# Next stage's loads, token tiles and a rotary table moved ahead of the barriers; context attention on three score slots and one accumulator

**Profiler page.** One profiled execution on the slowest core, in us unless ns is written; L12 is line 12 of the kernel. 1 busy time (PEld: TensorE's weight loads), 2 busy tenths in 40 slices (PEclk: granted clock), 3 DMA queues, 4 the chain that ended last, 5 costly groups with the idle time before them and its releaser, 6 DMA issues.

```text
span 3084.5 us, 48947 instructions; the slowest of 8 cores (3062.2 to 3084.5 us)
## 1 busy us (share of the span) xinstructions
PE 2685.3 (87%) x15511; PEld 1451.0 (47%) x15677; DVE 1824.8 (59%) x3086; ACT 1695.1 (55%) x2345; POOL 866.2 (28%) x859
## 2 busy tenths in 40 slices
PE   3587999989999997889988999999676999667999
PEld 3343333336666663434434666666333444343444
DVE  5565222258947934768876973882345881455872
ACT  1365999926625613679973652660364650483540
POOL 1222000014424424453331551550101441201540
PEclk9798999999999998999999999999888999888999
DMA  8501532025675566012231666556912555613665
GB/s 165 68 2 24 85 46 39 1 28 69 74 84 66 69 67 55 1 30 40 40 55 17 75 75 76 72 62 73 199 33 34 77 65 57 67 30 42 78 71 92
DMA packets 383106, 185.21 MB, mean 60 GB/s; under 512 B 192184, under 2 KB 376456, under 8 KB 382856
## 3 DMA queue, kind: packets, MB, share of 16 engines
q0 software_dynamic: 365056, 151.01, 41.9%
q1 hardware_dynamic: 17800, 31.06, 3.0%
HBM read 317.31 MB, written 15.73 MB: 108 GB/s over the span
## 4 chain that ended last, share of the span: by engine, by line
PE 51%; DVE 18%; issue 13%; ACT 11%; DMA 4%; POOL 2%; SPq 1%; DVEq 1%; ACTq 0%; another core or an unknown queue 0%; POOLq 0%
PE psall L848 40%; DVE zt L1497 7%; ACT PT L1141 6%; PE psall L922 3%; PE psall L992 2%; PE psall L1010 2%; DVE rl L1426 2%; DVE rl L1442 2%; DMA xst<-xs 1%; DVE QA L1447 1%; PE psall L934 1%; DVE zt L1499 1%; DMA ring<-w_in_even 1%; PE psall L1028 1%; DMA ys<-xst 1%
## 5 line engine op out<-in xcount | busy, mean ns | idle before, releaser
L848 PE MATMUL psall<-h,ring 128*128 128x343 bf16 (+2 forms) x5604 | 923.8, 327 | 22.5 <-ACT h L1175 16.4
L848 PEld LDWEIGHTS psall<-h,ring 128*128 128x128 bf16 x5632 | 548.3, 97 | 398.9 <-issue 28.6
L1184 ACT ACTIVATE zt<-psall,cwT 128x342 f32<-128x342 f32 (+1 forms) x704 | 471.6, 670 | 390.1 <-PE psall L848 237.0
L1141 ACT ACTIVATE PT<-psall,negB 128x1536 bf16<-128x1536 f32 (+1 forms) x464 | 590.4, 1347 | 45.0 <-PE psall L992 36.2
L1617 POOL TENSOR_TENSOR actT<-zt,zt 128x342 bf16<-128x342 f32 (+1 forms) x352 | 353.2, 1003 | 486.1 <-ACT zt L1191 362.2
L1499 DVE SCALAR_TENSOR_TENSOR zt<-psall,cwT,zt 128x342 f32<-128x342 f32 (+1 forms) x704 | 434.9, 618 | 75.7 <-DVE zt L1497 3.2
L848 PE MATMUL psall<-actT,ring 128*128 128x341 bf16 (+2 forms) x2802 | 465.6, 327 | 12.1 <-POOL actT L1617 7.6
L1497 DVE SCALAR_TENSOR_TENSOR zt<-psall,cwT,zt 128x342 f32<-128x342 f32 (+1 forms) x704 | 430.6, 612 | 48.5 <-ACT zt L1184 42.4
L848 PEld LDWEIGHTS psall<-actT,ring 128*128 128x128 bf16 x2816 | 274.6, 98 | 198.1 <-issue 15.1
L1010 PE MATMUL psall<-PT,VA 128*128 128x512 bf16 (+3 forms) x1419 | 330.1, 344 | 43.0 <-DVE QA L1447 22.6
L1503 DVE SCALAR_TENSOR_TENSOR xT<-psall,modT,xT 128x342 f32<-128x342 f32 (+1 forms) x128 | 79.0, 617 | 358.9 <-PE psall L848 358.9
(11 more groups left out here) (180 smaller groups left out, 2561.5 us busy)
## 6 DMA issues: line engine op xcount, KB each, us to landing
ring<-w_up POOLq DMA_DIRECT2D x132, 512.0 KB, 7.9
ring<-w_down POOLq DMA_DIRECT2D x48, 704.0 KB, 8.3
ring<-w_mod POOLq DMA_DIRECT2D x24, 1024.0 KB, 8.8
xst<-xs SPq DMA_DIRECT2D x16, 512.0 KB, 7.8
ys<-xst SPq DMA_DIRECT2D x16, 512.0 KB, 5.4
ring<-w_in_even POOLq DMA_DIRECT2D x4, 1024.0 KB, 17.5
ring<-w_in_odd POOLq DMA_DIRECT2D x32, 128.0 KB, 11.4
ring<-w_out_odd POOLq DMA_DIRECT2D x16, 256.0 KB, 6.8
```

The costliest lines, as they stand in the source:

```text
L848: last = mm(out, lhsT=l, rhs=r, start=(i == 0), stop=(i == len(pairs) - 1))
L1141: ac(out=b["PT"][s["x"] % 4][:, lo:hi], in_=score_banks(st, s["p"], lo, hi), func=AF.Exp, bias=negB[:, st.L:st.L + 1], scale=0.125).then_i ...
L1184: ac(out=b["zt"][s["x"] % 7][:, 0:ln], in_=bank5(s["m"])[:, first:first + ln], func=AF.Identity, bias=cwT[:, st.L, 3, jc:jc + 1], scale=cw ...
```

**Starting point.**

- median of 3 runs: 3177.93 us (3080.7, 3177.93, 3197.02)
- profiled execution, its own time: 3086.44 us
- its span (slowest core): 3084.5 us, cores 3062.2 to 3084.5
- granted clock, mean of each core: 0.953 to 0.957
- busy: PE, VectorE, ScalarE, GpSimd: 87%, 59%, 55%, 28%
- DMA: 185.21 MB, mean 60 GB/s

**Computes.**

```python
for layer in range(2):
    mod_c, mod_s = modulation(c_ctx, ...), modulation(c, ...)
    hc, hs = adaln(xc, mod_c[0], mod_c[1]), adaln(xs, mod_s[0], mod_s[1])
    # layer 0: 8 heads (2 KV) dense attention beside a chunked gating MLP, one output projection
    # layer 1: 16 heads (4 KV), window of +-128, a learned sink logit per head
    # context reads context only: q (b,256,h,64), no rotary; latent reads own keys + all context keys
    xc, xs = xc + mod_c[2] * out_c, xs + mod_s[2] * out_s
    xc = xc + mod_c[5] * conv_ffn(adaln(xc, mod_c[3], mod_c[4]), w_up, conv_w, conv_b, w_down)
    xs = xs + mod_s[5] * conv_ffn(adaln(xs, ...), ...)

def attend(q, k, v, mask=None, sink=None):
    s = einsum('bqhgd,bkhd->bhgqk', q, k) * 64 ** -0.5
    p = softmax(concat([s, sink], -1))[..., :-1] if sink is not None else softmax(s)
    return einsum('bhgqk,bkhd->bqhgd', p, v)
```

**Modification.** The projection weights of a stage enter the load list right after the FFN weights of the stage before, so that the first three of them can be issued during its last down products (two during the setup, for the first stage). The cosine table (ten VectorE operations) is computed in nine parts between the first token tiles and a tenth after the last, instead of all behind them. The first four context token tiles are loaded into buffers over the rotary tables, issued before the latent result is stored. The ones of VA are written ahead of the stage's first loads. In the context attentions, the eight PSUM banks are three score slots and one accumulator instead of two and two, and the value products run three groups behind instead of two.

```diff
--- before.py
+++ after.py
@@ -223,15 +223,17 @@
         tb = [o.tile("m8", 4, (("a_lx" if h == 0 else "d_lx"), n)) for h in range(2)]
         o.add("loadx", n=n, grp=grp, t=t, tb=tb)
 
-    o.add("rope", dst="S", i=0)
+    o.add("rope", dst="S", i=0, part=None)
     for b in range(4):
         for t in range(3 * b, 3 * b + 3):
             loadx("S", t)
+            if t < 9:
+                o.add("rope", dst="C", i=1, part=t)
         mod(0, b, first_mods[b])
     o.add("modfin", L=0, j0=8, n=o.count["mod"] - 1)
     for t in range(12, 16):
         loadx("S", t)
-    o.add("rope", dst="C", i=1)
+    o.add("rope", dst="C", i=1, part=9)
     o.add("consts")
     o.add("bar", n=o.num("bar"))
 
@@ -362,6 +364,15 @@
             if next(active[0], "end") == "end":
                 active.pop(0)
 
+    def proj_loads(st):
+        st.lkv = o.load("col", st=st, c0=st.KOFF, w=st.WKV)
+        st.lu = o.load("col", st=st, c0=768, w=512) if st.even else None
+        st.lvb = o.load("col", st=st, c0=1280, w=512) if st.even else None
+        st.lq = [o.load("q", st=st, m=m) for m in range(st.NQC // 4)]
+        st.hold = None if st.even or not st.S else o.load("hold", st=st)
+
+    stages = [Stage(grp, L) for grp in ("S", "P") for L in range(2)]
+    proj_loads(stages[0])
     for grp in ("S", "P"):
         T = TS if grp == "S" else TP
         if grp == "P":
@@ -369,25 +380,23 @@
                 loadx(grp, t)
             o.add("bar", n=o.num("bar"))
         for L in range(2):
-            st = Stage(grp, L)
+            st = stages.pop(0)
             S = st.S
             o.add("begin", st=st)
             st.last, st.lastk, st.bias = {}, {}, {}
-            lkv = o.load("col", st=st, c0=st.KOFF, w=st.WKV)
-            lu = o.load("col", st=st, c0=768, w=512) if st.even else None
-            lvb = o.load("col", st=st, c0=1280, w=512) if st.even else None
-            lq = [o.load("q", st=st, m=m) for m in range(st.NQC // 4)]
-            st.hold = None if st.even or not S else o.load("hold", st=st)
+            lkv, lu, lvb, lq = st.lkv, st.lu, st.lvb, st.lq
             ml1 = [o.load("mod", L=l, blk=b) for l, b in latent_mods(st)]
             wout = [o.load("wout", st=st, cb=cb) for cb in range(2)]
             nsb = 2 if S else 1
             ffn = [{"u": [o.load("up", st=st, u=u) for u in range(FC // 2)], "d": [o.load("down", st=st, co=co) for co in range(KC)]} for _ in range(nsb)]
+            if stages:
+                proj_loads(stages[0])
+            o.add("vones", st=st)
             o.need(st.hold or lq[-1], ahead=0)
             st.ada0 = o.count.get("ada", 0)
             o.add("shift", st=st)
             for _ in ada(st, 0):
                 pass
-            o.add("vones", st=st)
             gens = []
             for blk in range(st.nblk):
                 part = []
@@ -443,7 +452,7 @@
                             units.append(dict(c=c, hf=hf, q0=rg * 512, nq=512, groups=groups_latent(st, rg)))
                     else:
                         units.append(dict(c=c, hf=hf, q0=0, nq=1024, groups=[groups_context(i) for i in range(2)]))
-            lag = 3 if S else 2
+            lag = 3
             done_units = {}
             pend = []
             ml1 = list(ml1)
@@ -454,7 +463,7 @@
             def emit_pv(it):
                 u = it["u"]
                 if it["first"]:
-                    u["acc"], u["accf"] = o.tile("acc", 2, ("d_f", (u["n"], "f")))
+                    u["acc"], u["accf"] = o.tile("acc" if S else "acc_c", 2 if S else 1, ("d_f", (u["n"], "f")))
                 o.add("pv", st=st, **it)
                 return u if it["last"] else None
 
@@ -480,7 +489,7 @@
                         nspare += 1
                         if nspare % every == 0:
                             tail = o.num("mod")
-                    p, pf = o.tile("score", 2, ("a_x", g), *([("d_mod", (tail, 1))] if tail is not None else []))
+                    p, pf = o.tile("score" if S else "score_c", 2 if S else 3, ("a_x", g), *([("d_mod", (tail, 1))] if tail is not None else []))
                     x, xf = o.tile("PT", 4, ("p_pv", g))
                     it = dict(g=g, u=u, gr=gr, x=x, first=gi == 0, last=gi == len(u["groups"]) - 1)
                     o.add("att", st=st, p=p, pf=pf, xf=xf, **it)
@@ -598,7 +607,8 @@
                 o.add("fin", **late)
                 active = [a2(st, 1, pc, None) for pc in plans[sbi + 1][0]] if sbi + 1 < len(sblocks) else []
                 for co in range(KC):
-                    ld = o.need(ffn[sbi]["d"][co])
+                    last = stages and sbi + 1 == len(sblocks) and co == KC - 1
+                    ld = o.need(ffn[sbi]["d"][co], ahead=3 if last else 2)
                     for wi, (c0, N, at, ln) in enumerate(windows):
                         n = o.num("dn")
                         m, mf = o.tile("bank5", 5, ("d_dn", n))
@@ -608,6 +618,8 @@
                 while active:
                     step_gens(active, 1)
                 o.add("bar", n=o.num("bar"))
+        if grp == "S":
+            o.add("early", n=o.count["lx"])
         for t in range(T // 128):
             n = o.num("sx")
             tb = [o.tile("m8", 4, (("a_sx" if h == 0 else "d_sx"), n)) for h in range(2)]
@@ -717,6 +729,14 @@
 
 
     xst = [ar.alloc("xst", [128, 1024], F32) for _ in range(4)]
+    after_xst = ar.top
+    ar.top = rope_at
+    xpt = [ar.alloc("xpt", [128, 1024], F32) for _ in range(4)]
+    assert ar.top <= rope_end
+    ar.top = after_xst
+
+    def token_tile(s):
+        return (xst if s["grp"] == "S" else xpt)[s["t"] % 4]
 
 
     buf = {}
@@ -782,11 +802,11 @@
     flat = psall[:, :, :].rearrange("p b n -> p (b n)")
 
     def acc_banks(st, a):
-        at = 3072 + 512 * (a % 2) if st.S else 2048 + 1024 * (a % 2)
+        at = 3072 + 512 * (a % 2) if st.S else 3072
         return flat[:, at:at + (512 if st.S else 1024)]
 
     def score_banks(st, p, lo, hi):
-        at = (1536 if st.S else 1024) * (p % 2)
+        at = 1536 * (p % 2) if st.S else 1024 * (p % 3)
         return flat[:, at + lo:at + hi]
 
     def bank5(m):
@@ -877,7 +897,7 @@
                         pe.wait_ge(sg[name], key)
                     for cc in range(4):
                         c = 4 * h + cc
-                        i = nc.tensor.transpose(bank(m % 4)[:, cc * 128:(cc + 1) * 128], xst[s["t"] % 4][:, c * 128:(c + 1) * 128], ident[:])
+                        i = nc.tensor.transpose(bank(m % 4)[:, cc * 128:(cc + 1) * 128], token_tile(s)[:, c * 128:(c + 1) * 128], ident[:])
                     i.then_inc(*sg["p_lx"].mark((s["n"], h)))
             elif k == "cache" and s["t"] < 4:
                 st = s["st"]
@@ -1064,7 +1084,7 @@
                 ac(out=tmp_s[:, 4:5], in_=tmp_s[:, 3:4], func=AF.Exp, scale=-LN_THETA / 16.0).then_inc(*sg["a_set"].mark("inv"))
                 act.wait_ge(sg["d_set"], ("t", CVEC))
                 ac(out=scT[:].rearrange("p c r -> p r c"), in_=cT[:].rearrange("p (r c) -> p r c", r=2), func=AF.Silu).then_inc(*sg["a_set"].mark("sc"))
-            elif k == "rope":
+            elif k == "rope" and s["part"] in (None, 9):
                 act.wait_ge(sg["d_rope"], (s["i"], "x"))
                 ac(out=(ropeS if s["dst"] == "S" else ropeC)[:], in_=tmp_h[:], func=AF.Sin).then_inc(*sg["a_rope"].mark(s["i"]))
             elif k == "consts":
@@ -1245,25 +1265,34 @@
                 d, i = sg["d_rope"], s["i"]
                 shift = 0.0 if s["dst"] == "S" else float(np.pi / 2)
                 dst = (ropeS if s["dst"] == "S" else ropeC)[:]
...
+                for part in (range(10) if s["part"] is None else [s["part"]]):
+                    if part == 0:
+                        dve.wait_ge(sg["d_set"], "ang")
+                        if i:
+                            dve.wait_ge(sg["a_rope"], i - 1)
+                        tsc(out=tmp_h[:], in0=tmp_g[:], scalar1=shift, scalar2=1.0 / TWO_PI, op0=ALU.add, op1=ALU.mult).then_inc(*d.mark((i, 0)))
...
+                    else:
+                        dve.wait_ge(d, (i, 8))
+                        tsc(out=tmp_h[:], in0=tmp_h[:], scalar1=PI, scalar2=-PI, op0=ALU.min, op1=ALU.max).then_inc(*d.mark((i, "x")))
             elif k == "mod":
...
@@ -1634,11 +1663,14 @@
                 q(out=esink[:], in_=sink_c.partition_broadcast(128)).then_inc(*m.mark("all"))
             elif k == "bar":
                 bar(sp, "s_", s["n"])
-            elif k == "loadx":
+            elif k == "early":
+                for t in range(4):
+                    q(out=xpt[t][:], in_=xp[t * 128:(t + 1) * 128, :]).then_inc(*sg[f"m_x{t}"].mark(s["n"] + t))
+            elif k == "loadx" and (s["grp"] == "S" or s["t"] >= 4):
                 t = s["t"]
                 if t >= 4:
                     sp.wait_ge(sg["p_lx"], (s["n"] - 4, 1))
-                q(out=xst[t % 4][:], in_=(xs if s["grp"] == "S" else xp)[t * 128:(t + 1) * 128, :]).then_inc(*sg[f"m_x{t % 4}"].mark(s["n"]))
```

(27 more changed lines are left out.)

**Forecast.** The prediction took seam waits and, in the context attentions, the hold of the single accumulator as the bounds: 3086.4 - 50 (seams) + 75 (attentions) = 3111 us. It predicted 3112 us, range 3065 to 3200.

**Effect.** Run time went up by 1.8%.

| | before | after |
|---|---|---|
| times, us | 3080.7, 3083.77 | 3135.27 to 3139.96 (4 runs) |
| profiled execution, its own time / span, us | 3086.44 / 3084.5 | 3135.67 / 3134.1 |
| busy PE, VectorE, ScalarE | 87%, 59%, 55% | 86%, 58%, 54% |
| granted clock, mean of each core | 0.953 to 0.957 | 0.943 to 0.948 |

The ratio is 1.0178, 95% interval 1.016 to 1.0195: slower by some 55 us. Some executions, here those of 3177.93 and 3197.02 us before, ran slower on some or all cores, and all ratios and phase lengths of this document leave those executions or cores out.

The account below looks back on a forecast made before the run.

Parts of the forecast that it names:

- Attention term: Context attentions: two finishing chains on one accumulator follow each other, 12.4 us for two units, 70 us more, 75 in all.
- The clock: Context attentions: with TensorE emptier its clock may fall, adding up to 1.2 us per unit; 75 us taken instead of 70.
- The seam term: Waits between stages for transfers and one VectorE chain: 50 us saved together, with 35 to 65 possible.
- Start: Token load: ScalarE's 16.9 us wait for the cosine chain hides among token tiles, but DMA is full; 15 us saved.
- Step to the context tokens: TensorE's 13.6 us wait for xp: half the tiles will be there, and the weights too; 14 us saved.
- Between the latent layers: First projection waits for weights while ScalarE and VectorE normalise the first block; with the later query weights 12 us saved.
- between the context layers: First projection waits 11.68 us for weights while the first block is normalised; with the later query weights 9 us saved.
- The likeliest case: Whole kernel: 3112 us predicted, no change by 2%, chance 0.79.
- The strongest way to a slower kernel: Attentions at half clock, 96 us more, seams only 30 as normalisation and full DMA take their place: 3152 us; slower, 0.16.

**Why the prediction was wrong in size.**

**The main cause of the outcome.** The kernel took 1.0178 times as long because the context attentions went from 91.6 to 172.2 us, and they did because one accumulator is held from a unit's first value product until its finishing ends. With the seam changes alone, on two accumulators, the attentions took 31.1 and 60.0 us and the kernel 0.9891 of the time before; with the attention change alone 55.7 and 117.1 us and 1.0275. Two accumulators with value products three groups behind took 31.9 and 59.9 us, so the distance is innocent. And with one accumulator that a copy frees early, and the finishing behind the copy, two units of layer 1 took 8.5 us instead of 14.25, though VectorE had more to do. No run had three score slots with two accumulators, for which there are no banks.

**Attention term: the mechanism right, the sum near, in part by luck.** The prediction put the two finishing chains, 4.7 us on VectorE and 3.6 on ScalarE, end to end instead of side by side, with 1.6 us of matmuls for each unit, and got 12.4 us for two units, 70 us in all, 75 with a lower clock. Measured were 14.25 us and 80.6 in all. The two numbers do not fit each other as the prediction's do: 12 pairs of units at 14.25 instead of 6.5 us would be 93 us more. But before, the attentions took 91.6 us where 12 pairs at 6.5 make 78, so some 13 us of start and end stood there that the slow pace swallows. The pace was forecast 22 us too fast over all units, those 13 us were left out, and the two errors in part cancel. It also said that a third score slot hides nothing, since TensorE stops in order at the value product: in the trace, ScalarE waits 4.95 us for scores while the value products wait 4.20 us for the multiply.

**The clock: right in kind, taken too low.** 5 us were set down for it. The stretch of layer 1 ran at a granted clock of 0.64 instead of 0.89. Value, score and value matmuls took 2.72 us (2784.98 to 2787.70), while at full clock, in the run in which VectorE copied the accumulator and finished a unit only behind the next copy, they took 1.48 (0.60 us each, started 0.44 apart). That is 1.24 us for each of 24 units, the 1.2 that the prediction named as the most it could be: up to 30 us of the 80.6, as an estimate, since not every unit ran at 1.2 GHz (in the unit after this one the three groups took 2.32). The loss fed on itself: the waits emptied TensorE, and the lower clock lengthened what stood between the waits. By the Trainium skill, "TensorE: Matmul & The Clock Gate", section "What's actually happening", the throttled state is the default and activity releases it; the trace agrees, with PE busy 51.45 of 110 us at 0.64, and 35.83 of 56 us at 0.89.

**The seam term: the step that failed.** The prediction took 50 us for the four seams, with 35 to 65 possible; they gave 24.2, and the seam changes alone shortened the median span by 27.4. With 80.6 more and 27.4 less the sum would have been 3139.6 us, against 3135.67 measured. Seam by seam:

- Start: 15 taken, 14.5 measured (token load 57.1 to 42.6 us). The cosine chain on VectorE did hide among the tiles. (The projections behind it became 1.4 us longer.)
- Step to the context tokens: 14 taken, 1.7 measured (store and load 47.4 to 47.2, projections 103.6 to 102.1). Two waits of before were added up, 13.6 us for tiles and that for weights, as if taking each away saved it. Stores and tiles share DMA at 341 to 422 GB/s, so tiles asked for early delay the stores: on the traced core the first store's wait went from 6.04 to 9.00 us as the tile's 3.53 went. With the seam changes but without the early tiles that wait was 4.4 to 6.6 us over the cores, against 8.7 to 10.8 with them, and the stretch took 47.7 us against 48.3.
- Between the latent layers 12 taken, 4.3 measured; between the context layers 9 taken, 3.7 measured. The weights' wait of 11.68 us was read off the chain as a saving, though behind it stands the first block's normalisation, which was said to run meanwhile and then hardly subtracted. On the traced core, between the context layers, the first projection now starts 10.1 us behind the FFN's last multiply (2625.12 to 2635.26) instead of 14.6 (2623.23 to 2637.86). What is left is not the weights (chain of waits after the change, start us, us, what: two VectorE operations, the sums, then the steps of the normalisation on ScalarE):

```profile
2625.29 2.37 DVE hT L1325
2627.66 0.60 DVE QA L1357
...
2628.39 3.25 PE psall L916 x7
2631.71 1.28 ACT L1107
```

- A loss that the change made itself, and that the prediction put at nothing. The first of these operations, a cast on VectorE, took 0.69 us before and takes 2.37 now. The ones of VA are now written ahead of the loads, so GpSimd's memset begins with the cast (before, then after):

```profile
2623.40 0.69 DVE L1296 CAST hT<-modT 128x1024 bf16<-128x1024 f32 x1 [0.17 <-DVE xT L1503]
```

```profile
2625.29 2.37 DVE L1325 CAST hT<-modT 128x1024 bf16<-128x1024 f32 x1 [0.17 <-DVE xT L1532]
2625.30 1.81 POOL L1592 MEMSET VA<- 128x2048 bf16 x1 [2.98 <-DVE xT L1532]
```

In the four stages the cast now takes 2.82, 4.92, 1.49 and 2.37 us beside memsets of 2.23, 4.37, 0.96 and 1.81, on every core of every run with the seam changes, and about 0.69 in all four before and with the attention change alone. It lasts as long as the memset and 0.53 to 0.59 us more. Between the latent layers and between the context layers it stands in the chain of waits, so there it costs 4.2 and 1.7 us, an estimate from these lengths: no run moved the memset back alone.

**The size.** The likeliest case was slower by 25 us, 0.8%; it was some 55 us, 1.8%. It lay within the 2% that the prediction thought most likely and within its 3065 to 3200 us. The strongest way to a slower kernel, attentions at half clock and seams of only 30, named both parts of what happened; it gave 3152 us, and 3136 came.

**What to carry to other kernels.**

Before moving a PSUM bank from accumulators to score slots, add up what holds an accumulator: from the first product into it to the last read. With one of them, that sum and the products between is the pace of a unit (14.25 us for two here, against 6.5 with two accumulators), and slots upstream give nothing while the matmul queue is in order; an early copy out helps only if the copying engine isn't itself behind the last unit's finishing. The Trainium skill, "Perfetto Trace Analysis", section "Matmul Optimizations", asks that all 8 PSUM banks be used; here both kernels use all eight, and the split between the two roles made the attentions 80.6 us longer. A wait in the chain of waits is an upper bound of what its removal saves: look at what else ends soon after it, and for a transfer, whether the stretch it moves into is already full. And look at what an operation that is moved out of the way now runs beside.

**What the runs showed of the hardware that was not expected.**

- The half clock's share: a granted clock of 0.64 instead of 0.89 made the three groups of matmuls on the path 2.72 us instead of 1.48, up to 30 of the 80.6 us.
- Loads issued ahead of stores of the same stretch (341 to 422 GB/s in most slices) delayed the first store: its wait was 3.9 to 6.5 us over the cores before and 7.8 to 12.0 after, and with the seam changes alone it was 8.7 to 10.8 us with the early loads and 4.4 to 6.6 us without them.
- A VectorE cast of 0.69 us that began together with a GpSimd memset took the memset's length and 0.53 to 0.59 us more, up to 4.92 us beside one of 4.37.
